# A transformer layer on eight cores: raw and high parts of weight blocks get slots of their own, and the first two row chunks are projected together

### What does this kernel compute?

```
h = rmsnorm(x, g_pre_mix); z = h @ w_in            # one projection: q, k, v of both mixers, gates
y_a = nsa(...)          # 16 heads, 2 kv heads: compressed + selected + window attention, gated
y_r = retention(...)    # 4 heads, key 128, value 256; k_r and x rows of all 8 chunks form a state
mix = (m_a * (y_a @ w_branch_a) + m_b * (y_r @ w_branch_b)) @ w_out
x = x + rmsnorm(mix, g_post_mix)
h = rmsnorm(x, g_pre_ffn)
f = (silu(h @ w_ffn_gate) * (h @ w_ffn_up)) @ w_ffn_down      # 1024 -> 2816 -> 1024
x = x + rmsnorm(f, g_post_ffn)
```

### What was edited?

The raw area (with the low part in its place) and the area of the high part no longer come in pairs. There are five raw areas in the ring and three high areas; the fifth raw area serves as a high area until the attention. In the attention one more raw area joins; in the FFN there are eleven raw and six high areas, and the splitting engines wait for a high area to be free. The loads run in another order around the output projection. Splits of the FFN run one block less ahead. In the first stage the blocks of the retention keys come first, each is used for chunks 0 and 1 at once, and the loads, splits, gains and key and value outputs are reordered to suit. The two MLP weight loads move from GpSimd's queue to the common one, between blocks 12 and 13 and between 14 and 15. One block's split, some mask copies and the first four query copies move earlier or to ScalarE. Some semaphores are shared.

```diff
+FIRST = [B_KR, B_KR + 1, B_KV, B_KV + 1]
...
-JOIN = {B_WO: 6, B_WO + 1: 7, B_WO + 2: 8}
+JOIN = {B_FILL + 2: 6, B_FILL + 5: 7, B_WO: 8, B_WO + 1: 9, B_WO + 2: 10, B_WO + 3: 11, B_FFN: 12}
...
+HI_JOIN = {B_FFN + 1: 6, B_FFN + 2: 7, B_FFN + 3: 8}
+HI_SLOT, _round = list(range(6)), [0, 1, 2, 3]
+for _b in range(6, NB):
+    if _b == B_FILL:
+        _round.remove(3)
+    if _b in WHOLE:
+        HI_SLOT.append(None)
+        continue
+    HI_SLOT.append(HI_JOIN[_b] if _b in HI_JOIN else _round.pop(0))
+    _round.append(HI_SLOT[-1])
...
-            return [(raw[:, i, :], lo[:, i, :], hi[:, i, :]) for lo in [tile(scope, f"w_lo_{name}", [n, BLOCK], FR)]
-                    for hi in [tile(scope, f"w_hi_{name}", [n, BLOCK], FR)] for i in range(n)]
-
-        slots = weight_slots(ctx, "ring", 4)
+            lo = tile(scope, f"w_lo_{name}", [n, BLOCK], FR)
+            return [(raw[:, i, :], lo[:, i, :]) for i in range(n)]
+
+        def hi_slots(scope, name, n):
+            hi = tile(scope, f"w_hi_{name}", [n, BLOCK], FR)
+            return [hi[:, i, :] for i in range(n)]
+
+        ring = weight_slots(ctx, "ring", 5)
+        his = hi_slots(ctx, "ring", 3) + [ring[4][1]]
...
+        slots = ring[:4] + weight_slots(sc1, "more", 2)
+        his += hi_slots(sc1, "more", 2)
...
+        slots += [ring[4]] + weight_slots(sco, "spare", 1)
...
+        his += hi_slots(sc4, "late", 1)
         mixT = tile(sc4, "mix_T", [4, P])
-        tile(sc4, "left_free", [256])
-        tile(sc4, "gates_and_branches_in_place", [4 * D])
-        slots += weight_slots(sc4, "last", 2)
+        tile(sc4, "left_free", [1280])
+        tile(sc4, "w_spare_in_place", [BLOCK])
+        his += hi_slots(sc4, "gates_and_branches", 2)
+        slots += weight_slots(sc4, "last", 4)
...
+            if b == B_FILL + 2:
+                sp.wait_ge(multiplied, n_mult(last_hi(3, B_FILL)))
+            elif b == B_FILL + 5:
+                sp.wait_ge(v_lo, 2)
+            elif b == B_WO:
                 sp.wait_ge(multiplied, n_mult(B_FILL + 2 * FIRST_B - 1))
             elif b in JOIN:
                 sp.wait_ge(att_s, 2 * HEADS)
+                if b == B_FFN:
+                    sp.wait_ge(att_w, 3 * HEADS)
             sp.dma_start(raw_of(b), w_d[b, :, 0:BLOCK_WIDTH[b]]).then_inc(raw_loaded[SLOT[b]], 16)
 
+        def wait_hi_free(engine, b):
+            if b == B_FFN + 1:
+                engine.wait_ge(pv_done, PV_GROUPS)
+            elif b in HI_JOIN:
+                engine.wait_ge(mixed, 2)
+            elif b >= B_FILL:
+                engine.wait_ge(multiplied, n_mult(last_hi(HI_SLOT[b], b)))
+
         def split_act(act, b):
+            wait_hi_free(act, b)
             act.wait_ge(raw_loaded[SLOT[b]], 16 * SLOT_USE[b])
             nc.scalar.activation(split_of(b)[0], raw_of(b), ACT.Copy).then_inc(block_hi, 1)
...
+        def first_chunks_pe(pe):
+
+            for b, bank, done in ((B_KR, 3, kr_done), (B_KV, 0, kv_done)):
+                for k0, k1 in ((0, 2), (2, 4), (4, KC)):
+                    for c in range(2):
+                        if b == B_KR and k0 != 2:
+                            pe.wait_ge(x_lo, c + 1 if k0 == 0 else x_n(c))
+                        mm = project_pe(pe, ps[:, bank + c, :], *x_of(c), b, HALF, 4, k0, k1, wait=c == 0, count=False)
+                        if k1 == KC:
+                            mm.then_inc(done, 1)
+
         def stage1_pe(pe):
-            for c in range(CH):
+            first_chunks_pe(pe)
+            state_pe(pe, 0)
...
+            for first in (True, False):
+                for c in range(2):
+                    x_gain_pool(pool, c, first)
...
+            b = FIRST[0]
+            for c in range(2):
+                at = slice(c * BLOCK // 2, (c + 1) * BLOCK // 2)
+                x_turned(c, x_part(c, True), x_first_loaded[c])
+                sp.dma_start(raw_of(b)[:, at], w_d[b, :, at]).then_inc(raw_loaded[SLOT[b]] if c else first_loaded, 16)
+            for c in range(2):
+                x_turned(c, x_part(c, False), xt_loaded[c])
+            load_sp(sp, FIRST[1])
             x_rows(0)
+            load_sp(sp, FIRST[2])
+            x_rows(1)
+            load_sp(sp, FIRST[3])
...
             turned_q_dve(dve, 1)
             state_out_dve(dve, 2)
             state_split_dve(dve, 3)
+            split_dve(dve, B_FILL)
...
             for a in range(2):
                 src = ps[64 * a:64 * a + 64, Q_BANKS[g], :].rearrange("p (h n) -> p h n", h=4)
+                if g == 0:
+                    act.wait_ge(q_roped, 2)
+                    nc.scalar.activation(q1[0:64, a:4:2, :], src[:, 0:2, :], ACT.Copy).then_inc(q_set, 2)
                 nc.scalar.activation(q2[0:64, 8 * g + a:8 * g + 8:2, :], src, ACT.Copy).then_inc(q_hi, 1)
 
...
-            pool.wait_ge(multiplied, n_mult(B_QA))
-            for t in range(2):
-                pool.dma_start(w1[t][:], w_d[B_W1 + t]).then_inc(w1_loaded[t], 16)
...
-                return min(GATE_UP[i][1] + 5, NB - 3) if i < FCH - 1 else NB - 2
+                return min(GATE_UP[i][1] + 4, NB - 3) if i < FCH - 1 else NB - 2
...
-            for b in (*range(6, B_WA), B_WO, *range(B_WA, B_WA + 3), B_WO + 1, B_WO + 2, B_WA + 3, *range(B_WO + 3, NB)):
+            for b in range(6, B_FILL):
+                if b in (13, 15):
+                    sp.wait_ge(multiplied, n_mult(B_QA))
+                    t = (b - 13) // 2
+                    sp.dma_start(w1[t][:], w_d[B_W1 + t]).then_inc(w1_loaded[t], 16)
+                load_sp(sp, b)
+            for b in (*range(B_FILL, B_WA + 1), B_WO, *range(B_WA + 1, B_WO), *range(B_WO + 1, NB)):
```

More of the change, by code:

```diff
@@ L79, in earlier, with last_hi @@
     return found[-1] if found else None
+def last_hi(slot, b):
+    return [e for e in range(b) if HI_SLOT[e] == slot][-1]
 C_GT, C_DK, C_DQ, C_VALID = 0, KC, KC + 4 * CH, KC + 4 * CH + 4
@@ L135, in layer @@
         wrows = tile(scv, "win_kv_rows", [2, NWIN, P])
+        vs = tile(scv, "sel_v_rows", [CH, P])
         sc1 = ExitStack()
-        slots += weight_slots(sc1, "more", 2)
+        slots = ring[:4] + weight_slots(sc1, "more", 2)
+        his += hi_slots(sc1, "more", 2)
         xh0 = tile(sc1, "x_T_hi_even", [KC, P], FR)
@@ L189, in layer @@
         q2 = tile(sc3, "q_hi_lo", [HEADS, P], FR)
+        Ps = tile(sc3, "probs_sel", [3, S])
+        ya, yb, yT = (tile(sc3, n, [P]) for n in ("att_y_near", "att_y_far", "att_y_T"))
         q1 = tile(sc3, "q_hi_one", [4, P], FR)
         Pw = tile(sc3, "probs_win_cmp", [3, NWIN * P + DH])
-        Ps = tile(sc3, "probs_sel", [3, S])
         pth.append(tile(sc3, "probs_T_hi_odd", [2, HALF], FR))
@@ L196, in layer @@
         rg = tile(sc3, "row_weight", [4, 3])
-        ya, yb, yT = (tile(sc3, n, [P]) for n in ("att_y_near", "att_y_far", "att_y_T"))
+        wsel = tile(sc3, "sel_weight_T", [2, P])
         sc3.close()
@@ L202, in layer @@
         sco = ExitStack()
+        ysum = tile(sco, "att_y_parts", [2 * P])
         vS = tile(sco, "sel_v_hi_lo", [CH, KV, P], FR)
@@ L234, in layer @@
         y = tile(sc4, "out_rows", [D])
+        gain = tile(sc4, "gain_rows", [3, D])
         junk4 = y
@@ L240, in layer, with place_of @@
         first_loaded, first_hi, first_lo = sem("first_half_loaded"), sem("first_half_hi"), sem("first_half_lo")
+        def place_of(b):
+            return FIRST.index(b) if b < len(FIRST) else b
         w1_loaded = [sem("cmp_w1_k_loaded"), sem("cmp_w1_v_loaded")]
@@ L254, in split_of @@
         def split_of(b):
-            _, lo, hi = slots[SLOT[b]]
+            lo, hi = slots[SLOT[b]][1], his[HI_SLOT[b]]
             return hi[:, 0:BLOCK_WIDTH[b]], lo[:, 0:BLOCK_WIDTH[b]]
@@ L288, in hi_dve @@
         def hi_dve(dve, b):
+            wait_hi_free(dve, b)
             dve.wait_ge(raw_loaded[SLOT[b]], 16 * SLOT_USE[b])
@@ L295, in wait_hi @@
             else:
-                engine.wait_ge(block_hi, sum(e not in DVE_HI and e not in WHOLE for e in range(b + 1)))
+                engine.wait_ge(block_hi, sum(e not in DVE_HI and e not in WHOLE for e in range(place_of(b) + 1)))
         def split_pool(pool, b):
@@ L315, in wait_split @@
             else:
-                pe.wait_ge(block_lo, sum(e not in POOL_SPLITS and e not in WHOLE for e in range(b + 1)))
+                pe.wait_ge(block_lo, sum(e not in POOL_SPLITS and e not in WHOLE for e in range(place_of(b) + 1)))
         def split_dve(dve, b):
@@ L332, in project_pe @@
                 blk, r = b + k // per, k % per
-                if wait and r == 0 and blk > 0:
+                if wait and blk == FIRST[0] and r in (0, per // 2):
+                    pe.wait_ge(*((first_lo, 1) if r == 0 else (block_lo, 1)))
+                elif wait and r == 0:
                     wait_split(pe, blk)
-                elif wait and blk == 0 and r in (0, 2):
-                    pe.wait_ge(*((first_lo, 1) if r == 0 else (block_lo, 1)))
                 hi, lo = split_of(blk)
@@ L345, in layer @@
```

(183 more changed lines are left out.)

42 lines of the change are left out of this document (13 added, 29 removed).

### What does the profiler show before the change?

How to read it: one execution, slowest core, us unless ns; L and a number is a source line. 1 busy time by engine, 2 the same in 40 slices (tenths; PEclk the granted TensorE clock), 3 DMA queues, 4 the chain that set the end, 5 groups by cost and what they waited for, 6 DMA issues and landing times.

```text
span 519.3 us, 6766 instructions; the slowest of 8 cores (509.6 to 519.3 us)
## 1 busy us (share of the span) xinstructions
PE 469.1 (90%) x2461; PEld 392.1 (76%) x2461; DVE 367.5 (71%) x534; ACT 295.4 (57%) x474; POOL 237.9 (46%) x224
## 2 busy tenths in 40 slices
PE   0899899999999985998987989999899799999995
PEld 0578688888887875996876868888677578788874
DVE  2647657547328896467779878879746699987885
ACT  3545343242224673485794666776575659677673
POOL 1176236445524349429295987867782400000000
PEclk9999899999999998898998999999999989999999
DMA  7956320220043799424422233244378999999971
GB/s 201 334 190 195 81 83 1 82 81 7 35 148 110 252 295 318 92 88 156 162 81 81 83 119 124 82 161 166 134 271 242 329 361 320 340 347 343 344 289 40
DMA packets 15329, 93.08 MB, mean 179 GB/s; under 512 B 1984, under 2 KB 2112, under 8 KB 5824
## 3 DMA queue, kind: packets, MB, share of 16 engines
q1 hardware_dynamic: 13824, 86.57, 48.9%
q0 software_dynamic: 1472, 6.07, 4.3%
HBM read 90.25 MB, written 0.52 MB: 175 GB/s over the span
## 4 chain that ended last, share of the span: by engine, by line
PE 53%; DVE 19%; ACT 10%; DMA 8%; issue 6%; POOL 3%; SPq 1%; DVEq 0%; ACTq 0%; POOLq 0%
PE ps L325 14%; PE ps L327 14%; PE ps L326 14%; DMA w_raw_ring<-weights 7%; DVE w_lo_ring L321 5%; ACT w_hi_ring L278 3%; PE ps L1198 2%; PE ps L1180 2%; DVE neg_max L1354 2%; PE ps L706 2%; DVE w_hi_ring L290 2%; DVE probs_T_lo_even L1258 2%; PE ps L1487 1%; DVE probs_T_lo_odd L1258 1%; DMA x_rows<-x 1%
## 5 line engine op out<-in xcount | busy, mean ns | idle before, releaser
L321 DVE TENSOR_TENSOR w_lo_ring<-w_raw_ring,w_hi_ring 128x2048 fp32r<-128x2048 f32 (+1 forms) x35 | 84.5, 2428 | 12.7 <-ACT w_hi_ring L278 12.6
L278 ACT ACTIVATE w_hi_ring<-w_raw_ring 128x2048 fp32r<-128x2048 f32 (+1 forms) x38 | 71.0, 1878 | 24.3 <-DMA w_raw_ring<-weights 24.3
L308 POOL TENSOR_TENSOR w_lo_ring<-w_raw_ring,w_hi_ring 128x1024 fp32r<-128x1024 f32 x30 | 72.2, 2419 | 0.7 <-ACT w_hi_ring L284 0.7
L325 PE MATMUL ps<-w_hi_ring,x_T_hi_odd 128*128 128x512 f32 (+2 forms) x172 | 64.7, 376 | 5.1 <-DVE w_lo_ring L321 5.1
L327 PE MATMUL ps<-w_lo_ring,x_T_hi_odd 128*128 128x512 f32 (+2 forms) x172 | 63.7, 370 | 0.0
L326 PE MATMUL ps<-w_hi_ring,x_T_lo_odd 128*128 128x512 f32 (+2 forms) x172 | 63.5, 369 | 0.0
L517 DVE SCALAR_TENSOR_TENSOR ret_state_pre<-ps,const_table,ret_state_pre 128x512 f32<-128x512 f32 x48 | 33.3, 751 | 30.8 <-PE ps L327 30.7
L325 PEld LDWEIGHTS ps<-w_hi_ring,x_T_hi_odd 128*128 128x128 f32 x172 | 32.8, 191 | 10.9 <-issue 3.7
L325 PE MATMUL ps<-w_hi_ring,x_T_hi_even 128*128 128x512 f32 x64 | 26.3, 411 | 15.5 <-DVE w_lo_ring L532 12.4
L1379 POOL TENSOR_TENSOR probs_win_cmp<-probs_win_cmp,row_weight 128x640 f32<-128x640 f32 (+1 forms) x32 | 25.1, 805 | 31.7 <-DVE row_weight L1370 31.7
L325 PE MATMUL ps<-w_hi_ring,rows_T_hi 128*128 128x512 f32 x88 | 36.5, 415 | 1.7 <-DVE rows_T_lo L1470 1.7
(11 more groups left out here) (336 smaller groups left out, 1373.4 us busy)
## 6 DMA issues: line engine op xcount, KB each, us to landing
w_raw_ring<-weights SPq DMA_DIRECT2D x52, 1024.0 KB, 7.4
w_raw_last<-weights SPq DMA_DIRECT2D x11, 1024.0 KB, 11.1
w_raw_late<-weights SPq DMA_DIRECT2D x6, 1024.0 KB, 10.2
x_rows<-x SPq DMA_DIRECT2D x8, 512.0 KB, 4.1
x_T_raw<-x_T SPq DMA_DIRECT2D x7, 512.0 KB, 6.5
w_raw_more<-weights SPq DMA_DIRECT2D x2, 1024.0 KB, 10.5
gain_rows<-gains POOLq DMA_DIRECT2D x3, 512.0 KB, 10.1
rope_tables<-rope SPq DMA_DIRECT2D x1, 1152.0 KB, 21.2
```

Source lines behind the costliest of these rows:

```text
L278: nc.scalar.activation(split_of(b)[0], raw_of(b), ACT.Copy).then_inc(block_hi, 1)
L308: done = nc.gpsimd.tensor_tensor(lo[:, at], raw_of(b)[:, at], hi[:, at].bitcast(F32), ALU.subtract)
L321: nc.vector.tensor_tensor(lo, raw_of(b), hi.bitcast(F32), ALU.subtract).then_inc(block_lo, 1)
L325: nc.tensor.matmul(out, xh_, wh_, start=first, stop=False)
```

### How fast was the old version?

| | before |
|---|---|
| time, median of 3 runs | 519.47 us (517.31 to 519.78) |
| the profiled execution | 521.07 us, span of its slowest core 519.3 us (all cores 509.6 to 519.3) |
| busy share of the span | PE 90%, VectorE 71%, ScalarE 57%, GpSimd 46% |
| mean granted TensorE clock of that core | 0.976 |
| DMA | 93.08 MB, mean 179 GB/s |
| chain that ended last, by engine | PE 53%, VectorE 19%, ScalarE 10%, DMA 8% |

### What was expected?

The prediction took TensorE's matmul rate as the bound in most stretches, gains only where PE falls below it; 4 + 4 + 2.5 + 2 = 12.5 us, less 1.5 us, gave 11 us: 508.5 us, range 500 to 516.

### What happened to the run time?

Change in run time: +4.1%.

The changed kernel takes 540.17 us (median of six runs, 537.05 to 545.29), the kernel before 519.62 us (also of six): the ratio is 1.041 (95% interval 1.037 to 1.045), so it is 4.1% slower, 20.5 us.

What follows compares the result with a forecast made beforehand.

Steps and rivals of the forecast that it cites:

- waits that return: Whole kernel: 1.5 us taken off the 12.5 us of summed gains for waits that come back, leaving 11 us.
- the rival: Attention, three high areas: ScalarE's wait holds the softmax, 1 us for each of some 16 splits, about 524 us; slower 0.07.
- The start: First stage, 10 to 20 us: two chunks on each block let PE do more while loads arrive; 4 us net.
- 4 us for the MLP's weights: Second stage: PE's 5.7 us wait named only issue, read as weights loaded late on GpSimd's queue; earlier loading gains 4 us.
- 2 to 3 us for splits: PE's 8.2 us of waits for low parts: earlier first filler split and more raw blocks ahead gain 2 to 3 us.
- The FFN: FFN: four more raw areas get the last load out of the way, 2 us; the serial norm chain stays.

### Why was the prediction wrong?

Forecast were 508.5 us (500 to 516) from a sum of 11 us gained; measured were 540.17 us, 20.5 us lost. The gains were there, in part; a loss of 25.9 us in the attention outweighed them. The sum had only 1.5 us of "waits that return" against the gains.

**The main cause: three high areas in the attention instead of four, with the splits left at their places in the program.** A split writes into a high area that is free only once the block before it in that area has been multiplied. With four areas that block was done four of the 64 steps ahead of the split, with three it is due in the very step of the split or the one after. On core 5 ScalarE waited 22.3 us in 7 splits and VectorE 12.2 us in 7, which they did not do before, and behind each wait stood the softmax work that TensorE needed next. The attention went from 137.3 to 163.2 us (means of six cores). With the fourth high area given back, for one raw area less, and all else of the change kept, it took 137.2 us and the kernel 516.76 us. The kernel before with only the fourth high area taken away took 549.2 us (one run), its attention 164.1 us. And with three areas but every split two steps later the attention took 141.7 us on the core where it had taken 162.7 us, and the kernel 520.77 us: the number of areas hurt by way of the program order.

That a waiting instruction holds what stands behind it is seen in the timeline: a set of transposed probabilities was ready at 321.9 us, and ScalarE took it at 326.5 us, right behind a split that it had idled 5.19 us for. The Trainium skill says in "TensorE: Matmul & The Clock Gate" (Architectural detail) that ScalarE's and VectorE's queues are strictly first in, first out. The trace agrees with these 4.6 us.

**The step that failed: the rival was named and mispriced.** The prediction had "ScalarE waits for a free high area in program order and holds the softmax" as its strongest counter-case, at 1 us for each of some 16 splits and an end at 524 us, and gave slower a chance of 0.07. The price was a guess from no row, and the sum itself took none of it but those 1.5 us. The number of waits was about right, though VectorE, which makes 7 of the 15 splits, was not named. The measured wait is 34.5 us over 14 splits, 2.5 us each, and the attention lost 25.9 us. The chance could have been settled by the kernel's own tables: the place of each split is computed from the step in which the block four before it is multiplied, and the step of the block three before it stands in the same table. Reading off that the slack goes from four steps to none needs no run.

**About a third of the loss came by TensorE's clock.** On core 5 PE's idle time in the attention rose by 16.6 us (11.2 to 27.8 us) and its busy time by 8.7 us for the same 781 matmuls, with the granted clock at 0.93 instead of 0.98. As an estimate from the two clocks alone, 7% of 162.7 us less 2% of 137.4 us is 8.6 us, which fits. So about two thirds of this core's 25.3 us are waiting and one third is matmuls at the lower clock after it. With the fourth area back the clock was 0.98 again. In "TensorE: Matmul & The Clock Gate" (What's actually happening) the Trainium skill says that the throttled state is the default and activity lifts it; the runs agree in direction: more idle time, less clock.

**The start: 4 us forecast, 0.9 us measured.** The step that work on two chunks at once fills the time in which blocks arrive was half right: it gave 24 matmuls instead of 18 between 10 and 20 us. But the sum looked at weight blocks only. The table of rotations stands in the queue behind the first four blocks, in both kernels, and now it is in the chain:

```profile
7.40 22.45 DMA rope_tables<-rope
```

It lands at 29.9 us, and chunk 0's keys, needed for the first state product, could be rotated only then; the first rotation starts at 29.9 us, where it started at 29.4 us before. What an earlier table would give was not tried.

**The second stage: 4 us for the MLP's weights and 2 to 3 us for splits forecast, 3.9 us measured together.** The reading of PE's wait of 5.7 us before the MLP, which the trace names only as "issue", as weights landing late was right: before, the load was issued at 190.0 us and took 15.8 us to land, and the MLP started at 205.9 us; in the changed kernel it was issued at 171.2 us and took 10.5 us, and the wait is gone. The waits for low parts fell from 8.2 to 4.2 us over the whole span. What the forecast had not counted is what PE waits for next: 3.0 us for the compressed values' parts ahead of the first attention scores, a wait that was not there before, and 6.7 us with the fourth high area back. PE's waits on core 5, in the changed kernel and in that one:

```profile
PE ps L1232 <- DVE cmp_v_hi_lo L1108: 3.0, 1, 3.0
```

```profile
PE ps L1228 <- DVE cmp_v_hi_lo L1104: 6.7, 1, 6.7
```

**The FFN: 2 us forecast, 3.0 us measured.** The last weight load stood in the chain before, with 13.1 us; now none is among the chain's longest pieces after 400 us. PE kept its 115 matmuls in 25 us. The norm's chain of dependent steps stayed, as forecast: 82 matmuls in the 25 us around it, before 77.

Without the attention's loss these gains come to about 8 us by the stages (0.9 + 3.9 + 3.0), still under the 12.5 us forecast, and the kernel with the fourth area back kept 3.7 us of them in its time and 4.5 us in the mean span of the six cores (515.7 to 511.2 us).

### What carries over to other kernels?

When areas are taken from one ring to lengthen another, look up for each refill in which step of the program its last reader stands and in which step the refill itself: here a slack that went from four steps to none became a wait at 14 of 15 turns, on both engines that do the refills. Price such a wait with everything behind it in that engine's program, not with the length of the refill, and add what TensorE's clock takes: here it fell from 0.98 to 0.93 over the attention as PE's idle time rose, for 8.7 us more of busy time. If the area must go, move the refills later in program order until their last reader stands ahead of them; here two steps gave back 21 of 25 us on one core, and more steps were not tried.

### What did the runs show that was not expected?

How much a single idle gap costs behind it: the key half of the MLP has 32 matmuls. Before, they came after PE's wait; after, there is none. First the kernel before, its wait and its matmuls, then the changed one, both on core 0 (duration min/median/max in ns, then first and last start):

```profile
PE ps L706 <- issue: 7.0, 1, 7.0
```

```profile
L706 PE MATMUL ps<-cmp_in_k,cmp_w_k x32: 273/422/555, 201.4 to 207.2; 128*128 128x130 f32 x32
```

```profile
L786 PE MATMUL ps<-cmp_in_k,cmp_w_k x32: 273/273/273, 201.0 to 204.4; 128*128 128x130 f32 x32
```

And the windows view of the start of this work, before and after:

```profile
201.40:204.50 3.10, 3.06 (x14) 3.09 (x15) 0.00 (x0) 0.00 (x0) 3.02 (x4) 0.50 1.07 262
```

```profile
201.00:204.70 3.70, 3.70 (x36) 3.70 (x35) 2.98 (x3) 1.42 (x2) 0.00 (x0) 1.00 1.01 421
```

The same matmuls take 5.8 us after the wait and 3.4 us without it. After the wait the granted clock is 0.50, the lower of its two levels (1.2 and 2.4 GHz), and without it 1.00. So a wait of 7.0 us on that core cost 2.4 us more in the work that followed it.
